# A hybrid decoder layer on 8 cores: who weighs the probabilities of two attention branches

## The chip, the cores and the metric

The kernel is one program that runs on all 8 cores of one Trainium2 chip. Each core computes 128 of the 1024 rows of the output, and no core waits for another. The metric is the device time in microseconds of the slowest core; lower is better. Below, PE is TensorE, DVE is VectorE, ACT is ScalarE, and POOL (GpSimd) and SP (SyncE) keep their names of the profile.

## The reference, cut to what matters

One decoder layer for x of 1 x 1024 x 1024 in float32. Of its parts the change touches only the sparse attention: 16 heads of 64, with three branches whose outputs are weighed by gates and added.

```python
def _masked_softmax(s, mask):
    s = jnp.where(mask, s, NEG)
    m = jnp.max(s, axis=-1, keepdims=True)
    p = jnp.exp(s - m) * mask
    return p / jnp.maximum(jnp.sum(p, axis=-1, keepdims=True), 1e-30)

# for each block of 128 queries
o_cmp = p_cmp @ v_cmp      # compressed branch: 63 block summaries (64 columns in the kernel)
o_sel = p_sel @ v_sel      # selected branch: here all 1024 keys under the causal mask
o_win = p_win @ v_win      # local branch: a window of 512, 640 columns in the kernel
o = gb[..., 0:1] * o_cmp + gb[..., 1:2] * o_sel + gb[..., 2:3] * o_win
```

Around it the layer has an input norm, one combined projection, a four-head retention, gates that merge both mixers, an output projection and a SwiGLU network of 2816, all in float32 products.

## The kernel before, in words

Every float32 product is made of three products of rounded operands (`matmul3`, L329): high x high, low x high, high x low. So each weight block of 128 x 2048 needs a high part, written by ACT (L284, or in halves L290), and a low part, written by DVE (L327) or by GpSimd (L307, in halves L314). The blocks numbered 17 to 34 get their low part from GpSimd; from block 20 on this is done in two halves of 1024 columns, the first of which waits for both halves of the high part (`half_split_pool`, L309).

The order of every engine's work is written out by hand. Stage 1 makes keys, values and the retention's state, stage 2 the rest of the projections and the turned keys, stage 3 the attention, stage 4 the branch projections, the output projection and the feed-forward network. Engines meet in semaphores only, and each engine works its list in order.

Stage 3 has 64 steps, and its heads p = 0 to 15 go in pairs: `step(s)` gives head 2*(s//8) + s%2 and group s%8//2 of the four groups of key blocks. In each step PE turns up to four blocks of 128 probabilities (L1230, in the last group also the row weight of the selected branch, L1233), on even steps it makes half of the scores of a later head (L1206 to L1209), on odd steps the products with the values of two steps before (L1248), and then a share of the filler projections (L331 to L333). ACT copies the turned block rounded (L1302), and DVE subtracts that from it to get the low part (L1308). PE starts the turning of step s only when L1308 of step s-2 is done (L1227). ACT takes the exponentials (L1317) with the row maximum from DVE (L1406, L1408, L1409) and adds up the rows; PE makes a head's scores only when the exponentials of the head before have read the banks (L1215).

For each head DVE makes the weights of the three branches, `weights_dve` (L1411): the inverse of the row sum (L1417), then times the gate (L1422), both 128 x 1. Part 0 is the selected branch, part 1 the local and the compressed one. The selected branch is weighed after its product with the values (L1348). The other two are weighed in place before they are turned: `weigh_pool` (L1425) on GpSimd multiplies the 640 columns of the local branch and the 64 of the compressed one in `probs_win_cmp` by their row weights (L1431). PE waits for it before it turns groups 2 and 3 (L1225).

GpSimd's list in stage 3 (`stage3_pool`, L1434) is: low part of block 17; for heads 0 and 1 the low part of block 18 or 19, then the weighing; then by step: on s%4 = 1 the copy of a head's queries (L995), on s%8 = 3 the sum of a pair's output (L1366), on s%4 = 3 the weighing of the head `next_part(s-1)`, on s%8 = 6 the low part of the pair's output (L1371), once the retention's gating (L1114), and the halves of the low parts at the steps of `SPLIT_AT` (L1195).

DVE's list (`stage3_dve`, L1455) is: on odd steps `weights_dve` of the part whose exponentials were taken two steps before, then L1308 of the step, on even steps the maximum of a later part, on s%8 = 1 the sums of a pair (L1348, L1357), and the retention's statistics (L1007, L1093 to L1101) in the first ten steps. Heads 0 and 1 have their maximum and weights at the end of `stage2_dve` (L1080 to L1087).

Of the kernel before, what the change touches and what calls it, by code (L numbers as in the profile page):

```python
# [15 lines left out]
ALU = mybir.AluOpType  # L16
# [3 lines left out]
P = 128  # L20
# [75 lines left out]
def layer(nc, xt_d, x_d, w_d, const_d, rope_d, pad_d, gain_d, out_d):  # L96
    with ExitStack() as ctx:
        def sem(name):
            return ctx.enter_context(nc.semaphore(name))

        def tile(scope, name, shape, dt=F32):
            return scope.enter_context(nc.sbuf_tensor(name, [P, *shape], dt))
# [96 lines left out]
        rg = tile(sc3, "row_weight", [4, 3])  # L199
# [104 lines left out]
        def split_pool(pool, b):  # L304
            wait_hi(pool, b)
            hi, lo = split_of(b)
            nc.gpsimd.tensor_tensor(lo, raw_of(b), hi.bitcast(F32), ALU.subtract).then_inc(block_lo_pool, 1)  # L307
# [701 lines left out]
        def stage2_dve(dve):  # L1009
# [5 lines left out]
            for t, x in enumerate((kcs, vcs)):  # L1015
                pos = const[:, C_POS + 16 * t:C_POS + 16 * (t + 1)].rearrange("p (n r) -> p r n", n=2)
                for v in range(KV):
                    spare = x[0:64, v, :].rearrange("p (r e n) -> p r e n", e=2, n=CPITCH)[:, :, :, NCMP + 1:]
                    for e in range(2):
                        done = nc.vector.tensor_copy(spare[:, :, e, :], pos[64 * e:64 * e + 64])  # L1020
# [60 lines left out]
            max_dve(dve, 0, 1)  # L1081
            weights_dve(dve, 0, 0)
            weights_dve(dve, 0, 1)
            max_dve(dve, 1, 0)
            max_dve(dve, 1, 1)
            weights_dve(dve, 1, 0)
            weights_dve(dve, 1, 1)  # L1087

        def norm_stats_dve(dve):

            dve.wait_ge(bn, RH)
            for h in range(RH):
                nc.vector.bn_aggr(mv[:, h, :], bst[:, h, :]).then_inc(agg, 1)  # L1093
            dve.wait_ge(agg, RH)
            nc.vector.tensor_scalar(lnv[:, 0, :], mv[:, :, 1], EPS, None, ALU.add).then_inc(ln_ve, 1)
# [59 lines left out]
        att_c, att_w, att_p = sem("att_weight_steps"), sem("att_weights"), sem("att_probs_weighted")  # L1155
# [7 lines left out]
        BR = {"cmp": 0, "sel": 1, "win": 2}  # L1163
# [3 lines left out]
        STEPS = 4 * HEADS  # L1167
        O_BANK, F_BANK, T_BANK = 6, 7, 4

        def step(s):  # L1170

            return 2 * (s // 8) + s % 2, s % 8 // 2

        def turned_by(p, part):

            return 8 * (p // 2) + 4 * part + 3 + p % 2

        def next_part(s):

            return 2 * (s // 8) + 2 + s % 8 // 4, s % 4 // 2  # L1180
# [123 lines left out]
        def probs_dve(dve, s):  # L1304
            p, g = step(s)
            u, w = s // 2, len(GROUPS[g]) * P
            dve.wait_ge(pt_hi, s + 1)
            nc.vector.tensor_tensor(ptl[u % 2][:, s % 2, 0:w], ps[:, T_BANK + s % 2, 0:w],  # L1308
                                    pth[u % 2][:, s % 2, 0:w].bitcast(F32), ALU.subtract).then_inc(pt_lo, 1)

        def two_banks(b):
            return ps[:, b:b + 2, :].rearrange("p a n -> p (a n)")
# [89 lines left out]
        def max_dve(dve, p, part):  # L1402
            i = p % 2
            dve.wait_ge(att_s, 2 * p + part + 1)
            if part == 0:
                nc.vector.reduce_max(nm[:, i, 1:2], two_banks(0), AX.X, negate=True).then_inc(att_nm, 1)  # L1406
            else:
                nc.vector.reduce_max(nm[:, i, 2:3], two_banks(2)[:, 0:NWIN * P], AX.X, negate=True)  # L1408
                nc.vector.reduce_max(nm[:, i, 0:1], ps[:, 3, P:P + DH], AX.X, negate=True).then_inc(att_nm, 1)  # L1409

        def weights_dve(dve, p, part):  # L1411

            i = p % 2
            branches = (1,) if part == 0 else (2, 0)
            for n, b in enumerate(branches):
                dve.wait_ge(att_exp, 3 * p + 1 + part + n)
                nc.vector.reciprocal(li[:, i, b:b + 1], ls[:, i, b:b + 1]).then_inc(att_c, 1)  # L1417
            if p >= 4:
                dve.wait_ge(att_t, turned_by(p - 4, 1))
            for n, b in enumerate(branches):  # L1420
                dve.wait_ge(att_c, 3 * p + 1 + part + n)
                nc.vector.tensor_scalar(rg[:, p % 4, b:b + 1], li[:, i, b:b + 1], 1e30, gates[:, 3 * p + b:3 * p + b + 1],  # L1422
                                        ALU.min, ALU.mult).then_inc(att_w, 1)

        def weigh_pool(pool, p):  # L1425

            pool.wait_ge(att_w, 3 * p + 3)
            for kind, at in (("win", slice(0, NWIN * P)), ("cmp", slice(NWIN * P, NWIN * P + DH))):
                x = Pw[:, p % 3, at]
                w = rg[:, p % 4, BR[kind]:BR[kind] + 1].to_broadcast([P, at.stop - at.start])  # L1430
                done = nc.gpsimd.tensor_tensor(x, x, w, ALU.mult)  # L1431
            done.then_inc(att_p, 1)

        def stage3_pool(pool):  # L1434
            pool.wait_ge(cmp_lo, 2)
            split_pool(pool, B_FILL + 1)
            for p in range(2):
                split_pool(pool, B_FILL + 2 + p)
                weigh_pool(pool, p)
            for s in range(STEPS):  # L1440
                if s % 4 == 1 and s // 4 + 4 < HEADS:
                    query_pool(pool, s // 4 + 4)
                if s % 8 == 3 and s >= 8:
                    pair_add(pool, nc.gpsimd, s // 8 - 1)
                if s % 4 == 3 and s + 6 < STEPS:
                    weigh_pool(pool, next_part(s - 1)[0])
                if s % 8 == 6 and s >= 8:
                    pair_lo(pool, nc.gpsimd, s // 8 - 1)
                if s == NORM_AT + RH:
                    norm_pool(pool)  # L1450
                for b in SPLIT_AT:
                    if s in (SPLIT_AT[b], SPLIT_AT[b] + 1):
                        half_split_pool(pool, b, s - SPLIT_AT[b])

        def stage3_dve(dve):  # L1455
            for s in range(STEPS):
                if s % 2 == 1 and s >= 3 and s - 2 + 8 <= STEPS:
                    weights_dve(dve, *next_part(s - 3))
                probs_dve(dve, s)
                if s % 2 == 0 and s + 8 < STEPS:  # L1460
                    max_dve(dve, *next_part(s))
                for b in DVE_HI:
                    if s == SPLIT_AT[b] - 1:
                        hi_dve(dve, b)
                if s % 8 == 1 and s >= 8:
                    pair_sum_dve(dve, s // 8 - 1)
                for i in range(2):
                    if s - 1 == TURN_AT[i]:
                        rows_dve(dve, i)
                if s in range(2, 2 + RH):  # L1470
                    stats_dve(dve, s - 2)
                if s == 2 + RH:
                    norm_stats_dve(dve)
                if s == NORM_AT + 1:
                    norm_dve(dve)
            pair_sum_dve(dve, HEADS // 2 - 1)
            pair_add(dve, nc.vector, HEADS // 2 - 1)
            pair_lo(dve, nc.vector, HEADS // 2 - 1)
# [462 lines left out]
```

## Time and profile before

| | |
|---|---|
| Median of 3 runs | 504.32 us (504.03 to 504.76) |
| Profiled execution | 505.94 us, span 504.1 us on its slowest core, core 4 |
| Spans of the 8 cores in it | 496.5 to 504.1 us |
| PE busy | 465.6 us (92% of the span) |
| DVE busy | 351.5 us (70%) |
| ACT busy | 310.7 us (62%) |
| GpSimd busy | 241.2 us (48%) |
| Stage 3 | about 233 to 369 us of the span |

Times of lines are of core 4 where no core is named. The span runs from the first to the last instruction; the rest of the execution's time lies around it. A busy share is an average over stages with different limits, so what a change is worth has to be read from the stage where it happens. "Granted clock" is the share of TensorE's full speed.

### The profile page before, as it was taken

What the parts mean: (1) busy time and instruction counts of PE and PEld (TensorE: products, weight loads), DVE (VectorE), ACT (ScalarE), POOL (GpSimd) and SP (SyncE); (2) the same over time, 40 slices, a digit from 0 to 9 for tenths busy, and PEclk for the clock granted to TensorE, in tenths of its full rate; (3) what the DMA queues carried; (4) which work ended last, traced back from release to release, by engine and by line L of the source; (5) the groups of instructions that cost most, each with busy time, mean ns of one, the idle gap of its engine ahead of it and who ended that gap; (6) DMA issues with size and microseconds to landing.
All of it is one profiled execution on the core that took longest, in us unless ns stands there. A gap on an engine that the chain in (4) does not pass through costs nothing.

```text
span 504.1 us, 6784 instructions; the slowest of 8 cores (496.5 to 504.1 us)
## 1 busy us (share of the span) xinstructions
PE 465.6 (92%) x2461; PEld 389.4 (77%) x2461; DVE 351.5 (70%) x522; ACT 310.7 (62%) x496; POOL 241.2 (48%) x223
## 2 busy tenths in 40 slices
PE   0988999999999989999979999999989699999995
PEld 0766888888887869998858888888775477888774
DVE  1658657456346978875775777677667799888784
ACT  2556343343225475777979788787775758666682
POOL 1249747446344318949496888585971300000000
PEclk9999999999999989999987999999999799999999
DMA  7966220220125599924221422444569999999971
GB/s 166 299 243 239 84 85 1 85 83 1 42 80 187 171 294 286 298 105 166 85 92 77 145 106 94 158 168 168 183 234 310 368 297 317 333 343 341 345 267 42
DMA packets 15617, 93.08 MB, mean 185 GB/s; under 512 B 2016, under 2 KB 2144, under 8 KB 6240
## 3 DMA queue, kind: packets, MB, share of 16 engines
q1 hardware_dynamic: 14400, 88.67, 52.1%
q0 software_dynamic: 1184, 3.98, 3.2%
q8 instruction: 20, 0.33, 0.3%
q14 instruction: 13, 0.11, 0.1%
HBM read 90.25 MB, written 0.52 MB: 180 GB/s over the span
## 4 chain that ended last, share of the span: by engine, by line
PE 55%; DVE 13%; DMA 12%; ACT 10%; issue 4%; POOL 3%; SPq 2%; DVEq 0%; ACTq 0%; POOLq 0%
PE ps L331 15%; PE ps L333 14%; PE ps L332 14%; DMA rope_tables<-rope 4%; DMA w_raw_ring<-weights 4%; DVE w_lo_ring L327 4%; DMA gain_rows<-gains 3%; PE ps L1248 2%; PE ps L1230 2%; ACT w_hi_ring L284 2%; DVE probs_T_lo_even L1308 2%; ACT w_hi_ring L290 2%; PE ps L1209 1%; PE ps L755 1%; DVE neg_max L1406 1%
## 5 line engine op out<-in xcount | busy, mean ns | idle before, releaser
L327 DVE TENSOR_TENSOR w_lo_ring<-w_raw_ring,w_hi_ring 128x2048 fp32r<-128x2048 f32 (+1 forms) x34 | 80.8, 2390 | 16.3 <-ACT w_hi_ring L284 16.2
L284 ACT ACTIVATE w_hi_ring<-w_raw_ring 128x2048 fp32r<-128x2048 f32 (+1 forms) x37 | 68.9, 1874 | 22.1 <-DMA w_raw_ring<-weights 22.1
L314 POOL TENSOR_TENSOR w_lo_ring<-w_raw_ring,w_hi_ring 128x1024 fp32r<-128x1024 f32 x30 | 71.3, 2390 | 0.9 <-ACT w_hi_ring L290 0.5
L331 PE MATMUL ps<-w_hi_ring,x_T_hi_odd 128*128 128x512 f32 (+2 forms) x172 | 65.6, 381 | 2.6 <-DVE w_lo_ring L327 2.6
L332 PE MATMUL ps<-w_hi_ring,x_T_lo_odd 128*128 128x512 f32 (+2 forms) x172 | 64.4, 375 | 0.0
L333 PE MATMUL ps<-w_lo_ring,x_T_hi_odd 128*128 128x512 f32 (+2 forms) x172 | 64.3, 374 | 0.0
L545 DVE SCALAR_TENSOR_TENSOR ret_state_pre<-ps,const_table,ret_state_pre 128x512 f32<-128x512 f32 x48 | 33.1, 751 | 30.2 <-PE ps L333 30.2
L331 PE MATMUL ps<-w_hi_ring,x_T_hi_even 128*128 128x512 f32 x64 | 25.6, 401 | 15.2 <-DVE w_lo_ring L561 13.3
L331 PEld LDWEIGHTS ps<-w_hi_ring,x_T_hi_odd 128*128 128x128 f32 x172 | 33.5, 195 | 8.0 <-DVE w_lo_ring L327 3.4
L1308 DVE TENSOR_TENSOR probs_T_lo_even<-ps,probs_T_hi_even 128x512 fp32r<-128x512 f32 x32 | 22.0, 686 | 24.0 <-ACT probs_T_hi_even L1302 24.0
L1431 POOL TENSOR_TENSOR probs_win_cmp<-probs_win_cmp,row_weight 128x640 f32<-128x640 f32 (+1 forms) x32 | 24.1, 776 | 29.7 <-DVE row_weight L1422 29.6
L331 PE MATMUL ps<-w_hi_ring,rows_T_hi 128*128 128x512 f32 x88 | 36.4, 414 | 1.8 <-DVE rows_T_lo L1523 1.4
L333 PEld LDWEIGHTS ps<-w_lo_ring,x_T_hi_odd 128*128 128x128 f32 x172 | 33.4, 194 | 5.8
L332 PEld LDWEIGHTS ps<-w_hi_ring,x_T_lo_odd 128*128 128x128 f32 x172 | 33.3, 194 | 4.6
L332 PE MATMUL ps<-w_hi_ring,rows_T_lo 128*128 128x512 f32 x88 | 35.1, 399 | 0.0
L333 PE MATMUL ps<-w_lo_ring,rows_T_hi 128*128 128x512 f32 x88 | 35.0, 398 | 0.0
L290 ACT ACTIVATE w_hi_ring<-w_raw_ring 128x1024 fp32r<-128x1024 f32 x30 | 31.7, 1060 | 1.9 <-DMA w_raw_ring<-weights 1.9
L1308 DVE TENSOR_TENSOR probs_T_lo_odd<-ps,probs_T_hi_odd 128x512 fp32r<-128x512 f32 (+1 forms) x32 | 17.6, 554 | 13.8 <-ACT probs_T_hi_odd L1302 13.7
L331 PEld LDWEIGHTS ps<-w_hi_ring,x_T_hi_even 128*128 128x128 f32 x64 | 12.3, 193 | 18.1 <-issue 13.3
L333 PE MATMUL ps<-w_lo_ring,x_T_hi_even 128*128 128x512 f32 x64 | 25.4, 397 | 0.0
L332 PE MATMUL ps<-w_hi_ring,x_T_lo_even 128*128 128x512 f32 x64 | 25.4, 397 | 0.0
L327 DVE TENSOR_TENSOR w_lo_last<-w_raw_last,w_hi_last 128x2048 fp32r<-128x2048 f32 x10 | 22.8, 2287 | 1.5 <-ACT w_hi_last L284 1.5
(333 smaller groups left out, 1346.8 us busy)
## 6 DMA issues: line engine op xcount, KB each, us to landing
w_raw_ring<-weights SPq DMA_DIRECT2D x51, 1024.0 KB, 7.4
w_raw_last<-weights SPq DMA_DIRECT2D x11, 1024.0 KB, 10.8
w_raw_late<-weights SPq DMA_DIRECT2D x6, 1024.0 KB, 10.6
x_rows<-x SPq DMA_DIRECT2D x8, 512.0 KB, 3.7
x_T_raw<-x_T SPq DMA_DIRECT2D x6, 512.0 KB, 4.6
w_raw_ring<-weights SPq DMA_DIRECT2D x4, 512.0 KB, 10.4
w_raw_more<-weights SPq DMA_DIRECT2D x2, 1024.0 KB, 9.4
gain_rows<-gains POOLq DMA_DIRECT2D x3, 512.0 KB, 9.1
```

Source lines behind the costliest of these rows:

```text
L284: nc.scalar.activation(split_of(b)[0], raw_of(b), ACT.Copy).then_inc(block_hi, 1)
L290: done = nc.scalar.activation(split_of(b)[0][:, at], raw_of(b)[:, at], ACT.Copy)
L314: done = nc.gpsimd.tensor_tensor(lo[:, at], raw_of(b)[:, at], hi[:, at].bitcast(F32), ALU.subtract)
L327: nc.vector.tensor_tensor(lo, raw_of(b), hi.bitcast(F32), ALU.subtract).then_inc(block_lo, 1)
L331: nc.tensor.matmul(out, xh_, wh_, start=first, stop=False)
L332: nc.tensor.matmul(out, xl_, wh_, start=False, stop=False)
L333: return nc.tensor.matmul(out, xh_, wl_, start=False, stop=last)
L545: nc.vector.scalar_tensor_tensor(out=G[:, f, :], in0=ps[:, 5 + i % 3, :], scalar=g, in1=G[:, f, :], op0=ALU.mult, op1=ALU.add).then_inc(g_ ...
L1230: mm = nc.tensor.transpose(ps[0:w, T_BANK + s % 2, j * P:(j + 1) * P], (Ps if kind == "sel" else Pw)[:, p % 3, kb * P:kb * P + w], ident)
L1248: mm = nc.tensor.matmul(ps[:, O_BANK, at].rearrange("p (a n) -> p a n", a=2), v, part[u % 2][0:w, :, j * P:(j + 1) * P], start=g in (0, 2) ...
L1308: nc.vector.tensor_tensor(ptl[u % 2][:, s % 2, 0:w], ps[:, T_BANK + s % 2, 0:w], pth[u % 2][:, s % 2, 0:w].bitcast(F32), ALU.subtract).the ...
L1431: done = nc.gpsimd.tensor_tensor(x, x, w, ALU.mult)
```

## The change

The weighing of the local and the compressed branch moves from GpSimd to DVE. The operation on GpSimd is a tensor_tensor with the row weight broadcast along the row; on DVE it is a tensor_scalar that takes the row weight as a scalar of its partition. Its place moves too. On GpSimd it stood behind the splits of the steps up to s%4 = 3; on DVE it stands directly behind the weights of part 1 of the same head, in front of L1308 of steps 5, 9, 13 and so on to 57, and for heads 0 and 1 at the end of stage 2. The wait for the row weights stays, now on DVE itself. GpSimd's list is otherwise as before, and so are the lists of PE, ACT and SP.

```diff
@@ stage2_dve
             weights_dve(dve, 0, 0)
             weights_dve(dve, 0, 1)
+            weigh_dve(dve, 0)
             max_dve(dve, 1, 0)
             max_dve(dve, 1, 1)
             weights_dve(dve, 1, 0)
             weights_dve(dve, 1, 1)
+            weigh_dve(dve, 1)
...
-        def weigh_pool(pool, p):
-            pool.wait_ge(att_w, 3 * p + 3)
+        def weigh_dve(dve, p):
+            dve.wait_ge(att_w, 3 * p + 3)
             for kind, at in (("win", slice(0, NWIN * P)), ("cmp", slice(NWIN * P, NWIN * P + DH))):
                 x = Pw[:, p % 3, at]
-                w = rg[:, p % 4, BR[kind]:BR[kind] + 1].to_broadcast([P, at.stop - at.start])
-                done = nc.gpsimd.tensor_tensor(x, x, w, ALU.mult)
+                done = nc.vector.tensor_scalar(x, x, rg[:, p % 4, BR[kind]:BR[kind] + 1], None, ALU.mult)
             done.then_inc(att_p, 1)
...
@@ stage3_pool
             for p in range(2):
                 split_pool(pool, B_FILL + 2 + p)
-                weigh_pool(pool, p)
...
-                if s % 4 == 3 and s + 6 < STEPS:
-                    weigh_pool(pool, next_part(s - 1)[0])
...
@@ stage3_dve
                 if s % 2 == 1 and s >= 3 and s - 2 + 8 <= STEPS:
                     weights_dve(dve, *next_part(s - 3))
+                    if next_part(s - 3)[1] == 1:
+                        weigh_dve(dve, next_part(s - 3)[0])
                 probs_dve(dve, s)
```

## Rows read from the trace of the kernel before

**Rows 1.** The page, part 1: engine, busy us, share of the span, instructions.

```profile
PE 465.6 (92%) x2461; PEld 389.4 (77%) x2461; DVE 351.5 (70%) x522; ACT 310.7 (62%) x496; POOL 241.2 (48%) x223
```

**Rows 2.** Busy time by stretch: stretch, length, busy us of each engine, granted clock, DMA share, GB/s.

```profile
258.00:266.00 8.00, 3.89 (x14) 2.81 (x15) 6.43 (x8) 5.30 (x11) 6.48 (x6) 0.66 0.20 57
...
266.00:274.00 8.00, 8.00 (x41) 7.13 (x40) 4.97 (x13) 6.76 (x17) 4.99 (x5) 0.70 0.19 78
...
282.00:290.00 8.00, 8.00 (x54) 7.09 (x53) 5.35 (x15) 6.75 (x16) 6.13 (x7) 1.00 0.31 103
```

**Rows 3.** Waits, 225 to 370 us: who waited for whom, total us, times, longest.

```profile
POOL probs_win_cmp L1431 <- DVE row_weight L1422: 29.6, 10, 8.2
...
PE ps L1230 <- DVE probs_T_lo_odd L1308: 4.3, 2, 2.4
```

**Rows 4.** Groups by line and shape, GpSimd, 226 to 369 us: busy us, mean ns, idle before.

```profile
L314 POOL TENSOR_TENSOR w_lo_ring<-w_raw_ring,w_hi_ring 128x1024 fp32r<-128x1024 f32 x30 | 71.3, 2390 | 0.9 <-ACT w_hi_ring L290 0.5
...
L1431 POOL TENSOR_TENSOR probs_win_cmp<-probs_win_cmp,row_weight 128x640 f32<-128x640 f32 x16 | 20.1, 1256 | 29.7 <-DVE row_weight L1422 29.6
```

**Rows 5.** Groups by line and shape, DVE, whole span.

```profile
L1030 DVE CAST masks_r<-const_table 128x128 fp32r<-128x128 f32 x1 | 0.2, 217 | 0.0
...
L1032 DVE CAST masks_r<-const_table 128x64 fp32r<-128x64 f32 x1 | 0.2, 186 | 0.0
...
L1070 DVE TENSOR_SCALAR gates<-gates,const_table 128x16 f32<-128x16 f32 x1 | 0.2, 240 | 0.0
```

**Rows 6.** Timeline, 247 to 265 us: start us, us, engine, line, operation, count.

```profile
248.07 7.13 POOL L314 TENSOR_TENSOR w_lo_ring<-w_raw_ring,w_hi_ring 128x1024 fp32r<-128x1024 f32 x3
...
259.16 4.67 POOL L314 TENSOR_TENSOR w_lo_ring<-w_raw_ring,w_hi_ring 128x1024 fp32r<-128x1024 f32 x2
...
264.03 0.45 POOL L1366 TENSOR_TENSOR att_y_T<-att_y_near,att_y_far 128x128 f32<-128x128 f32 x1
...
249.08 1.43 DVE L1095 TENSOR_SCALAR ret_ln<-ret_mean_var 128x4 f32<-128x4 f32 x1
...
260.59 3.91 DVE L1101 SCALAR_TENSOR_TENSOR ret_ln<-ret_mean_var,ret_ln 128x4 f32<-128x4 f32 x1
```

**Rows 7.** Timeline of core 0, 378 to 392 us, GpSimd, then DVE.

```profile
383.96 3.58 POOL L1783 TENSOR_TENSOR gain_rows<-gain_rows 128x1024 f32<-128x1024 f32 x1 [0.82 <-DMA gain_rows<-gains]
...
382.26 7.43 DVE L327 TENSOR_TENSOR w_lo_ring<-w_raw_ring,w_hi_ring 128x2048 fp32r<-128x2048 f32 x2
```

**Rows 8.** Timeline, 220 to 236 us, GpSimd, DVE, then PE.

```profile
221.60 9.16 POOL L307 TENSOR_TENSOR w_lo_ring<-w_raw_ring,w_hi_ring 128x2048 fp32r<-128x2048 f32 x2 [6.44 <-DVE cmp_v_hi_lo L1077]
...
232.17 4.60 POOL L307 TENSOR_TENSOR w_lo_ring<-w_raw_ring,w_hi_ring 128x2048 fp32r<-128x2048 f32 x1
...
227.26 0.34 DVE L1422 TENSOR_SCALAR row_weight<-row_sum_inv,gates 128x1 f32<-128x1 f32 x2
...
229.16 1.23 DVE L1406 TENSOR_REDUCE neg_max<-ps 128x1 f32<-128x1024 f32 x1 [1.57 <-PE ps L1209]
...
233.86 0.48 PE L1206 MATMUL ps<-sel_k_hi_twice,q_hi_lo 128*128 128x512 f32 x1
...
235.75 0.63 PE L1230 MATMUL ps<-const_table,probs_sel 128*128 128x128 f32 x4 [0.17 <-DVE probs_T_lo_even L1308]
```

**Rows 9.** Timeline, 241 to 248 us, DVE, ACT, then PE.

```profile
246.19 0.33 DVE L1422 TENSOR_SCALAR row_weight<-row_sum_inv,gates 128x1 f32<-128x1 f32 x2
...
241.41 2.01 ACT L290 ACTIVATE w_hi_ring<-w_raw_ring 128x1024 fp32r<-128x1024 f32 x2
...
247.27 0.41 PE L1230 MATMUL ps<-const_table,probs_win_cmp 128*128 128x128 f32 x2 [0.34 <-DVE probs_T_lo_even L1308]
```

**Rows 10.** Timeline, 356 to 361 us, ACT, DVE, then PE.

```profile
356.73 1.06 ACT L290 ACTIVATE w_hi_ring<-w_raw_ring 128x1024 fp32r<-128x1024 f32 x1
...
359.43 0.68 DVE L1308 TENSOR_TENSOR probs_T_lo_even<-ps,probs_T_hi_even 128x512 fp32r<-128x512 f32 x1
...
360.31 0.60 PE L1230 MATMUL ps<-const_table,probs_sel 128*128 128x128 f32 x4
```

## The prediction

> **What bounds the kernel now.** I read the page first, then the busy time by stretch, the waits between 225 and 370 us (the attention stage, where the changed lines run), and last the timelines of DVE and GpSimd side by side. The page shows PE busy 92% of the span against 70% for DVE and 48% for GpSimd [rows 1]. The stretches show that the attention stage is paced by PE alone for most of its length: in 282 to 290 us PE is busy for all of 8.00 us. Only around 258 to 266 us does it fall to 3.89 us, and there the granted clock is 0.66 [rows 2]. Of the waits of that stage the largest on PE itself is 4.3 us in two pieces, the longer 2.4, and both are waits for DVE's low parts of the turned probabilities; GpSimd waits 29.6 us in ten pieces for DVE's row weights [rows 3]. So GpSimd's weighing is late behind DVE, not ahead of PE: it gates nothing, because a head's weighed rows are turned only about 7 steps after they are ready. What PE does need from DVE, every step, is L1308 of two steps before. DVE's queue is what this change lengthens.
>
> **What goes.** 16 pairs on GpSimd, of which the local branch's took 1.26 us each and 20.1 in all [rows 4]; the compressed one's have a tenth of the columns. They hid beside PE, so their removal gives nothing by itself. But it alters when GpSimd runs its weight splits (L314, 2.39 us each half [rows 4]): today a finished high part waits in GpSimd's queue behind a weighing that waits for DVE; after the change the split starts as soon as ACT's high part ends.
>
> **What is added, alone.** 16 pairs on DVE. The trace has no 640-wide one-source operation from SBUF on DVE, so I bound it: the casts of 128 and 64 columns took 217 and 186 ns [rows 5], 0.48 ns per column, and 217 + 512 x 0.48 = 0.46 us for 640; a 16-wide tensor_scalar with a pointer scalar took 0.24 [rows 5], my value for the 64-wide one. Together 0.7 us. From the other side, at one column per cycle as in the 128x512 subtractions (0.68 us [rows 10]), the pair is 0.86 + 0.24 = 1.1 us. I take 0.7: it is a one-source operation as the casts are. Most steps have 0.8 to 2.5 us between L1308's end and PE's use of it, so this alone would stall PE at three heads only.
>
> **What is added by GpSimd's port.** This is the part that decides. DVE's L1095, a tensor_scalar of four columns, took 1.43 us, from 249.08 to 250.51, and GpSimd's split begun at 248.07 ended at about 250.45: DVE sat until that instruction was over, then went ahead of GpSimd's next one [rows 6]. Who is next goes by who asked first: on core 0 GpSimd's L1783, begun at 383.96, took 3.58 us, and the second of DVE's two L327, issued after it, ended only at 382.26 + 7.43 = 389.69, where two undisturbed ones take 4.6 [rows 7]. The 1-wide row weights did not wait beside a running split (0.34 us for two, beside the one of [rows 8]), but 640 and 64 columns are even and one-source like L1095. So I let the local-branch product wait for the running GpSimd instruction, and the compressed one, asked for last, for the next if it is queued.
>
> *Heads 0 and 1.* The row weights of head 0 end at 227.6. GpSimd runs two whole-block splits from 221.60 for 9.16 us, each 4.6, until 230.8 [rows 8]. The local product runs to 231.2. The third split, which stands at 232.17 today, is queued now and holds the port for its 4.60 us, to 235.8; the compressed product ends at 236.0. Behind it stands L1406 of head 1 (today 229.16, 1.23 us), so its maximum comes at 237.2 and ACT's exponential (1.1 us) at 238.4. PE needs that before its scores at 233.86. Then head 1's other maximum, exponential and weights (2.3 us), its own product (0.7) and L1308 (0.7) put the first low part at 242.1, where PE would take it at 235.75 [rows 8]: +6.4 us. If the compressed product gets in directly, it is 1.6.
>
> *Head 2.* The high part of one block ends at 242.4 [rows 9] and that of the next, read the same way, at 244.8, so GpSimd splits without a break from 242.4, changing instruction at 247.3 and, after the local product, at 250.2. DVE asks at 246.5, ends the two products at 247.8 and 250.4 and L1308 at 251.1. PE, which was already waiting for that L1308 when it started at 247.27 [rows 9], starts at 251.2: +3.9.
>
> *Later heads.* A split collides when ACT finishes a high part just ahead of the weighing. Against the order of the steps this holds for seven later heads, read in the same way: the delay of L1308 less the time PE has in hand. Head 3: +1.9. Head 4: +1.0. Head 5: 2.1 - 0.9 = +1.2. Head 6: 2.1 - 0.8 = +1.3 (for these two only the short cast of L995 is queued behind the split). Head 13: 2.8 - 1.5 = +1.3. Head 14: 2.2 - 0.1 = +2.1. Head 15, the last, in full: ACT's high part ends at 357.8, GpSimd's halves then run to 360.2 and, after the local product, 363.1; DVE, ready at 359.5, has both products by 363.3, 3.9 later than L1308 started today (359.43); it ended at 360.11 and PE took it at 360.31: +3.7 [rows 10]. Heads 7 to 12 weigh while GpSimd has no split, 0.7 us inside slack.
>
> *What goes with it.* L1101, a four-column operation with two SBUF inputs, took 3.91 us at 260.59, while GpSimd had two splits and two small ones to 264.48 [rows 6]; it made the 2.4 us wait of PE [rows 3]. With the splits earlier, GpSimd is idle there: -2.4.
>
> **The sum.** 6.4 + 3.9 + 1.9 + 1.0 + 1.2 + 1.3 + 1.3 + 2.1 + 3.7 - 2.4 = 20.4 us. PE is the pace-maker between these places, so stalls add. The clock is left at nothing: core 4 may lose some of its 0.66 stretch [rows 2], and the new pauses may bring others as long. The profiled execution took 505.94 for a span of 504.1; 504.1 + 20.4 + 1.8 = 526.3, and 1.8 is what lies around the span. The median of the runs shown, 504.32, is 1.6 below the profiled one: 524.7, **525 us**.
>
> The Trainium skill, "SBUF — State Buffer", section "Who interferes with whom", says that a DVE operation in a two-port mode and a GpSimd instruction exclude each other for the whole instruction, whoever issues first. L1095 agrees at 1.43 us; L1101 does not, as it sat through four instructions. By the page each wait ends with one instruction; by L1101 it need not.
>
> **Rivals.**
> *The compressed product is not overtaken.* It is issued just before the local one ends, and DVE might keep the port. For it: on DVE small neighbours follow each other without gaps. Against: rows 7. The terms become 1.6, 1.4, 0.5, 0.7, 0.9, 1.0, 1.3, 2.1, 1.3 less 2.4: 8.4 us, 512.7.
> *DVE is starved.* As L1101 did, each product waits for all that GpSimd has queued: heads 2, 3, 4 and 15 lose one more split each, some 2 us after slack: 8 us more, 533. Against: L1095 got in between two splits.
> *Faster.* The products run on DVE's own port, as the 1-wide ones do, for 0.7 to 1.1 us. Then only heads 2, 14 and 15, where PE has under 0.2 us in hand, cost about 0.7 each, 2.1 in all; the 2.4 of L1101 goes, and with it, if the clock fell again because of that pause, the stretch from 266 to 274 at 0.70, in which 8 x 0.30 = 2.4 us were lost [rows 2]. 504.3 + 2.1 - 2.4 - 2.4 = 501.6. The condition is that no wide one-source operation waits for GpSimd.
> The Trainium skill, "GPSIMD Engine Reference", section "4.1 Engine selection", sends elementwise work to VectorE, GpSimd being about 2 times slower on two inputs. By rows 4 and 5 the local product falls from 1.26 to an estimated 0.46 us, which supports this rival; it is a rule of durations, and PE waits for neither duration here.
> *No change.* The waits fall into slack, since DVE idles before many L1308: 504.3.
>
> **Chances.** Forecast 0.48; not overtaken 0.22; starved 0.12; faster 0.12; nothing 0.06. A measurement of this kernel tells about 0.2% from no change. Faster 0.12, same 0.05, slower 0.83. The range leaves out the last two cases and some of the starved one: 508 to 533, the price of the unknown order at the port.
>
> **What would show it.** In the changed trace: the 640-wide product's shortest duration near 0.46 us but its mean well above 1; long ones ending with a GpSimd L307 or L314; the 64-wide one up to 2.4 us and once 4.6; L1101 under 0.5 us; PE waiting for L1308 in the stretch 233 to 252 us by about 10 us, and at heads 14 and 15; GpSimd's busy time down by more than 20 us. I am wrong if the products' means equal their shortest, if the long ones end elsewhere than GpSimd's instructions, or if they are long and PE still does not wait.

## The result: 530.3 us, 25 us slower

The changed kernel took 530.3 us (median of 5 runs) against 504.8 for the kernel before in the same measurement: ratio 1.050, 95% interval 1.048 to 1.053, +25.5 us. Forecast were 525 and the range 508 to 533. The profiled execution has spans of 523.3 to 528.3 us. In some executions, whatever the kernel, the cores of one die show a lower granted clock and the time is longer: the ratios here and below leave these out, and for the last three kernels of the experiments, where nearly all were like that, they are taken from the spans of cores 0 to 3. Part 1 of the page of the kernel after, where [rows 1] stand for before:

```profile
PE 472.5 (89%) x2461; PEld 394.7 (75%) x2461; DVE 379.7 (72%) x554; ACT 311.5 (59%) x496; POOL 221.4 (42%) x191
```

DVE is busy 28.2 us more. Sixteen undisturbed pairs, at 0.71 us each (measured below), would add 11 us. So more than half of the addition is waiting, which the trace counts as busy time of the instruction that waits. The groups by line and shape of DVE, kernel after, core 4 (count, busy us, mean ns), show it in the products:

```profile
L1432 DVE TENSOR_SCALAR probs_win_cmp<-probs_win_cmp,row_weight 128x640 f32<-128x640 f32 x16 | 20.2, 1261 | 0.6
L1432 DVE TENSOR_SCALAR probs_win_cmp<-probs_win_cmp,row_weight 128x64 f32<-128x64 f32 x16 | 16.0, 997 | 0.0
```

One source line of both, kernel after, core 4 (ns shortest/median/longest):

```profile
L1432 DVE TENSOR_SCALAR probs_win_cmp<-probs_win_cmp,row_weight x32: 241/553/4569, 226.1 to 382.4; 128x640 f32<-128x640 f32 x16, 128x64 f32<-128x64 f32 x16
```

An undisturbed 640-wide product lasts 553 ns and an undisturbed 64-wide one 249, and they overlap: a pair is over in 0.71 us. But a 64-wide one took 4569 ns, 18 times as long, and the means, 1261 and 997 ns, are 2.3 and 4 times the undisturbed durations. The durations go by what GpSimd is doing. The timeline of heads 5 and 6, kernel after, core 4, GpSimd first, then DVE (start us, us):

```profile
282.49 2.37 POOL L314 TENSOR_TENSOR w_lo_ring<-w_raw_ring,w_hi_ring 128x1024 fp32r<-128x1024 f32 x1 [0.75 <-ACT w_hi_ring L290]
284.81 0.55 POOL L995 CAST q_hi_one<-q_hi_lo 64x128 fp32r<-64x128 f32 x1
285.33 2.35 POOL L314 TENSOR_TENSOR w_lo_ring<-w_raw_ring,w_hi_ring 128x1024 fp32r<-128x1024 f32 x1
...
284.03 3.71 DVE L1432 TENSOR_SCALAR probs_win_cmp<-probs_win_cmp,row_weight 128x640 f32<-128x640 f32 x2
287.66 0.68 DVE L1310 TENSOR_TENSOR probs_T_lo_even<-ps,probs_T_hi_even 128x512 fp32r<-128x512 f32 x1
```

The pair of head 5 is asked for at 284.03 and is over at 287.7, with the second split of GpSimd. The 640-wide one (1.19 us by its own record) waited for the end of the first split, the 64-wide one (2.60 us) through the short cast and the second split. L1310, which PE waits for, starts at 287.66. What PE does around it, kernel after, core 4:

```profile
283.94 0.66 PE L1232 MATMUL ps<-const_table,probs_sel 128*128 128x128 f32 x4
...
288.48 1.09 PE L1232 MATMUL ps<-const_table,probs_sel 128*128 128x128 f32 x4 [2.27 <-DVE probs_T_lo_even L1310]
...
291.18 0.41 PE L1250 MATMUL ps<-probs_T_lo_even,sel_v_hi_lo 128*128 128x256 f32 x1
...
296.90 0.28 PE L1250 MATMUL ps<-probs_T_hi_odd,sel_v_hi_lo 128*128 128x256 f32 x1
```

PE waits 2.27 us, and the same four turns then take 1.09 us in place of 0.66, a product of the same shape, 256 columns, 0.41 in place of 0.28. The pause costs twice: once as a wait, and once as slower matmuls behind it. In the busy time by stretch that is the column of the granted clock (the number before the DMA share). Before, core 4, the probabilities stage as a whole:

```profile
223.61:367.50 143.89, 136.31 (x828) 116.35 (x827) 99.78 (x255) 114.80 (x233) 113.29 (x90) 0.96 0.38 139
```

After, core 4, the same stage, with three of the six stretches of 8 us in which the clock was below 1.00:

```profile
222.06:390.64 168.58, 143.58 (x829) 120.73 (x827) 129.35 (x287) 115.28 (x233) 91.42 (x58) 0.94 0.34 119
...
250.00:258.00 8.00, 4.29 (x21) 3.83 (x20) 6.94 (x19) 4.82 (x12) 6.30 (x4) 0.79 0.00 0
...
274.00:282.00 8.00, 5.82 (x27) 4.74 (x27) 5.13 (x12) 6.32 (x16) 7.33 (x5) 0.79 0.05 17
...
290.00:298.00 8.00, 8.00 (x37) 7.10 (x38) 5.24 (x13) 5.01 (x10) 2.61 (x2) 0.68 0.00 0
```

"The stage" is from here on the time from the first maximum of head 0 to the last turn of local or compressed probabilities. It went from 143.9 to 168.6 us on core 4; as the median of 8 cores from 143.3 to 169.1, so it holds the whole loss. PE's busy time for the same matmuls rose from 136.3 to 143.6: of the 24.7 us, 7.3 are matmuls at the lower of the two clock levels, 17.4 are PE standing idle. And one thing was gained: the wait of L1101, as forecast, and that of L1095 with it. The four-column operations of the normalization, kernel after, timeline of core 4:

```profile
256.23 0.17 DVE L1097 TENSOR_SCALAR ret_ln<-ret_mean_var 128x4 f32<-128x4 f32 x1
...
268.63 0.16 DVE L1103 SCALAR_TENSOR_TENSOR ret_ln<-ret_mean_var,ret_ln 128x4 f32<-128x4 f32 x1
```

Before they took 1.43 and 3.91 us [rows 6].

Where PE loses what, read from the starts of its 64 turning steps, counted from head 0's first maximum, median of the cores, after less before (the product of head p stands in front of the low parts of step 4p - 3, so its part begins two steps behind that):

| part | forecast us | measured us |
|---|---|---|
| heads 0 and 1 | 6.4 | 5.2 |
| head 2 | 3.9 | 5.3 |
| head 3 | 1.9 | 0.1 |
| normalization (L1101 gone) | -2.4 | -5.1 |
| head 4 | 1.0 | 2.9 |
| head 5 | 1.2 | 5.5 |
| head 6 | 1.3 | 2.4 |
| heads 7 to 12 | 0 | 1.1 |
| head 13 | 1.3 | 2.1 |
| head 14 | 2.1 | 3.1 |
| head 15 | 3.7 | 3.0 |
| sum | 20.4 | 25.6 |

### The profile page after: what moved, and what is told of

Read it like the earlier page. It is cut to its first block, busy times and chain, and to the rows that moved or that the text cites. A ratio compares the mean times of both kernels' runs of the same rounds, so it can differ in the third digit from the quotient of the medians.

```text
span 528.3 us, 6784 instructions; the slowest of 8 cores (523.3 to 528.3 us)
## 1 busy us (share of the span) xinstructions
PE 472.5 (89%) x2461; PEld 394.7 (75%) x2461; DVE 379.7 (72%) x554; ACT 311.5 (59%) x496; POOL 221.4 (42%) x191
## 4 chain that ended last, share of the span: by engine, by line
PE 49%; DVE 19%; DMA 14%; ACT 9%; issue 4%; POOL 3%; SPq 2%; DVEq 0%; ACTq 0%; POOLq 0%
PE ps L331 13%; PE ps L333 12%; PE ps L332 12%; DMA w_raw_last<-weights 5%; DVE probs_win_cmp L1432 5%; DMA rope_tables<-rope 4%; DVE w_lo_ring L327 3%; DMA gain_rows<-gains 3%; PE ps L1232 3%; PE ps L1250 3%; DVE probs_T_lo_even L1310 2%; DVE neg_max L1408 2%; PE ps L755 1%; DMA w_raw_ring<-weights 1%; ACT probs_T_hi_even L1304 1%
## 5 line engine op out<-in xcount | busy, mean ns | idle before, releaser
L314 POOL TENSOR_TENSOR w_lo_ring<-w_raw_ring,w_hi_ring 128x1024 fp32r<-128x1024 f32 x30 | 71.6, 2401 | 62.4 <-ACT w_hi_ring L290 62.4
L327 DVE TENSOR_TENSOR w_lo_ring<-w_raw_ring,w_hi_ring 128x2048 fp32r<-128x2048 f32 (+1 forms) x34 | 79.2, 2344 | 13.1 <-ACT w_hi_ring L284 13.0
L1310 DVE TENSOR_TENSOR probs_T_lo_even<-ps,probs_T_hi_even 128x512 fp32r<-128x512 f32 x32 | 22.0, 686 | 27.6 <-ACT probs_T_hi_even L1304 27.6
L1432 DVE TENSOR_SCALAR probs_win_cmp<-probs_win_cmp,row_weight 128x640 f32<-128x640 f32 (+1 forms) x32 | 34.1, 1108 | 0.6
L1232 PE MATMUL ps<-const_table,probs_win_cmp 128*128 128x128 f32 x96 | 16.8, 286 | 13.7 <-DVE probs_T_lo_even L1310 12.2
L1232 PE MATMUL ps<-const_table,probs_sel 128*128 128x128 f32 x128 | 20.5, 287 | 9.3 <-DVE probs_T_lo_even L1310 5.6
L1232 PEld LDWEIGHTS ps<-const_table,probs_sel 128*128 128x128 f32 x128 | 16.3, 147 | 14.6 <-issue 7.2
```

The source lines that it names most:

```text
L314: done = nc.gpsimd.tensor_tensor(lo[:, at], raw_of(b)[:, at], hi[:, at].bitcast(F32), ALU.subtract)
L327: nc.vector.tensor_tensor(lo, raw_of(b), hi.bitcast(F32), ALU.subtract).then_inc(block_lo, 1)
L1232: mm = nc.tensor.transpose(ps[0:w, T_BANK + s % 2, j * P:(j + 1) * P], (Ps if kind == "sel" else Pw)[:, p % 3, kb * P:kb * P + w], ident)
L1432: done = nc.vector.tensor_scalar(x, x, rg[:, p % 4, BR[kind]:BR[kind] + 1], None, ALU.mult)
```

## The experiments

The port theory, so called after the way to SBUF that the two engines would share (the traces show the waits, not the way): DVE's tensor_scalar and scalar_tensor_tensor of four columns or more, from SBUF to SBUF, get to run only when GpSimd's running instruction is over, and at times only after several more. Not every wide DVE instruction is of this kind. In the changed kernel, core 4, the retention's statistics over 256 columns, also read from SBUF, took 0.42 us in the middle of a split (GpSimd, then DVE):

```profile
246.43 7.31 POOL L314 TENSOR_TENSOR w_lo_ring<-w_raw_ring,w_hi_ring 128x1024 fp32r<-128x1024 f32 x3 [13.03 <-ACT w_hi_ring L290]
...
249.56 0.42 DVE L1007 BATCH_NORM_STATS2 ret_bn<-ret_y 128x6 f32<-128x256 f32 x1
```

The experiments ran on other chips than the first result, on which the kernel before took 521.1 us (runs e1 to e4), 507.2 (e5 to e8) and 534.0 (e9 to e11), with lower clocks outside the stage (the kernel of run e2 was granted 0.94 to 0.95 over its span and 1.00 in the stage). So two things are compared. One is the ratio to the kernel before on the same chip. The other is the length of the stage against the 143.3 us of the first chip, the only one with a trace of the kernel before; that this carries over rests on the changed kernel, 169.1 us there and 169.7 on another chip. "Shift" is by how much a turning step of PE starts later than in the kernel before, counted from head 0's first maximum.

### Products in a form that does not wait

```diff
-done = nc.vector.tensor_scalar(x, x, rg[...], None, ALU.mult)
+done = nc.vector.tensor_scalar(x, x, rg[...], 0.0, ALU.mult, ALU.add,
+                               accum_out=wsum[...])
```

> DVE weighs, but by the form of tensor_scalar that also writes the row's sum, which I expect to use DVE's own port only; per head about 0.86 + 0.25 us and two short readings of the sum (some 1.3 us, against 0.80 us for the undisturbed pair after the change). Theory (DVE waits for GpSimd's instructions at their common port): no product longer than 1 us, whatever GpSimd does; heads 0 and 1 cost about 1 us, heads 2, 14 and 15 about 1.3 us each, the wait of L1101 is gone (-5): 505 us, 501 to 510. Rival (it is the work that now stands in front of L1308): 16 x 0.5 us more of it than after the change, 530 us or above. If products still take 2 us and end with GpSimd's splits, this form shares the port too and the run tells only that.

Measured: ratio 1.018 (1.015 to 1.021), the stage 10.7 us longer than before instead of 26 (10.4 by the shift of its last step). DVE by line and shape, this kernel, core 4:

```profile
L1433 DVE TENSOR_SCALAR_CACHE_REDUCE probs_win_cmp<-probs_win_cmp,row_weight 128x640 f32<-128x640 f32 x16 | 14.1, 880 | 0.6
L1433 DVE TENSOR_SCALAR_CACHE_REDUCE probs_win_cmp<-probs_win_cmp,row_weight 128x64 f32<-128x64 f32 x16 | 4.4, 275 | 0.0
```

The mean is now the duration in every head, 880 and 275 ns, also beside a running split. The product by itself is slower than the undisturbed one (1.08 us a pair against 0.71), and the kernel is 3% faster than the changed one. So most of the loss is in the waits, not in the work on DVE. But 5 us of what was left were something else. The timeline of the same kernel, core 4, GpSimd, then DVE:

```profile
246.42 7.01 POOL L315 TENSOR_TENSOR w_lo_ring<-w_raw_ring,w_hi_ring 128x1024 fp32r<-128x1024 f32 x3
253.36 0.30 POOL L996 CAST q_hi_one<-q_hi_lo 64x128 fp32r<-64x128 f32 x1
...
246.70 6.75 DVE L1098 TENSOR_SCALAR ret_ln<-ret_mean_var 128x4 f32<-128x4 f32 x1
```

L1098 is L1095 of before, the same four columns. It asks 0.28 us after a split has begun and gets to run when three of them are over, on every core. In the kernel before it got in after the first of three [rows 6].

### The same with one-column statistics

```diff
-nc.vector.tensor_scalar(lnv[:, 0, :], mv[:, :, 1], EPS, None, ALU.add)
+for h in range(RH):
+    nc.vector.tensor_scalar(lnv[:, 0, h:h + 1], mv[:, h, 1:2], EPS, None, ALU.add)
```

(and L1103 in the same way)

> The products in the accumulating form (880 ns in every head, no wait for the port), and the normalization's two small operations over four columns as one-column instructions as well. Port theory: in the run with the accumulating products alone the 4-column tensor_scalar waited 6.75 us through three splits and a cast of GpSimd, and PE's steps 9 to 11 were 5 us later than in the steps before them. With one-column instructions that wait goes, so the shift at steps 9 to 11 is under 2.5 us where it was 6 to 9, and the end of the stage is 10.4 - 4 = 6 to 7 us later than in the kernel before: ratio 1.018 - 0.008 = 1.010. Rival: the 5 us come from the longer products of heads 1 and 2 on DVE (2 x 0.6 us more, and the chain behind them) and the small operation only fills an idle time: then the shift at steps 9 to 11 stays at 6 to 9 us and the ratio at 1.018.

Measured: ratio 1.009 (1.006 to 1.013). The shift at PE's steps 9 to 11 fell from 6 to 9 us to 1.1, and the stage is 5.0 us longer than before. The wait of the small operation had cost 5 us. The busy time by stretch of this kernel, core 4, over the stage:

```profile
224.34:372.37 148.03, 135.14 (x828) 113.44 (x827) 112.28 (x325) 115.18 (x233) 89.48 (x58) 1.00 0.37 133
```

Without waits for the port the granted clock is 1.00 over the whole stage and PE's busy time is 135.1 us, near the 136.3 of before. The changed kernel on the same chip had a granted clock of 0.92 to 0.95 there. So the lower clock went with the pauses. The 5.0 us that stay are a net. The shift falls by 3.3 us between steps 12 and 13, where L1101 had held PE (the one-column form alone, below, gains 3 us there), so the products on DVE's chain cost about 8 us here, at 1.08 us a pair.

### GpSimd waits for the products

In front of the split or copy that stands where GpSimd weighed before, it now waits for DVE's product:

```diff
                 split_pool(pool, B_FILL + 2 + p)
+                pool.wait_ge(att_p, p + 1)
...
+                if s % 4 == 3 and s + 6 < STEPS:
+                    pool.wait_ge(att_p, next_part(s - 1)[0] + 1)
```

> The change as it is, but GpSimd waits for DVE's product at the places of its list where it weighed before, so its splits start no earlier than in the kernel before. Theory (collisions with splits): only the products of heads 0 and 3 still meet a running split; heads 0/1 +1.6, head 3 +1.9, heads 2, 14, 15 +0.8 each, L1101 waits as it did before: 511 us, 506 to 515. Rival (work in front of L1308, or the clock): DVE has the same work in the same place, 530 us.

Measured: ratio 1.004 (1.002 to 1.007), the stage 3.0 us longer (2.7 at its last step). DVE's products in this kernel, core 4, and who waited for them:

```profile
L1432 DVE TENSOR_SCALAR probs_win_cmp<-probs_win_cmp,row_weight x32: 241/402/2657, 228.1 to 361.4; 128x640 f32<-128x640 f32 x16, 128x64 f32<-128x64 f32 x16
...
  POOL w_lo_ring L314: 41.0, 10
```

GpSimd's splits now wait 41.0 us, in ten pieces, and still the stage is only 3.0 us longer: 23 of the 26 us are gone, with the same work on DVE. No 64-wide product took over 255 ns on any core. The 640-wide ones of heads 0 and 3 still met a split already running (2.66 and 2.38 us on core 4).

> DVE weighs, GpSimd waits for each product where it weighed itself before, and the two small operations of the normalization are one-column instructions. Port theory: the run with the waits alone was 2.7 us longer in the stage (ratio 1.0044), with the 4-column operations still waiting 2.42 and 0.51 us. Taking these away gives back 2 to 2.5 us: ratio 0.999 to 1.001, against 0.995 for the kernel before with one-column operations. So DVE's product with the port free is worth no gain here, even then. Rival (with the port free, the change is what its sizes say, 1.2 us less in GpSimd's list per head, and this is the first version that is faster than the kernel before with the same one-column edit): ratio under 0.993.

The two edits together: ratio 1.005 (1.003 to 1.007), the stage 3.0 us longer. The forecast of 0.999 to 1.001 missed: the narrow form gave nothing here. On core 4 it took away the wait of the small operation, and head 3's pair, asked for earlier, met a worse one (GpSimd, then DVE):

```profile
252.18 0.28 POOL L995 CAST q_hi_one<-q_hi_lo 64x128 fp32r<-64x128 f32 x1
252.44 2.37 POOL L314 TENSOR_TENSOR w_lo_ring<-w_raw_ring,w_hi_ring 128x1024 fp32r<-128x1024 f32 x1
...
252.18 3.14 DVE L1435 TENSOR_SCALAR probs_win_cmp<-probs_win_cmp,row_weight 128x640 f32<-128x640 f32 x2
```

Here the 640-wide product itself (2.98 us, and 2.98 to 3.01 on every core) was passed over by a split that stood behind the instruction it had met.

### The small operations alone

The kernel before, with L1095 and L1101 as four one-column tensor_scalars each.

> The kernel before with L1095 and L1101 (four columns, 1.43 and 3.91 us beside GpSimd's splits) written as four one-column tensor_scalars each, which do not wait for GpSimd. Theory: each group takes 0.6 us, PE's 2.4 us wait at step 13 goes, with part of the half-clock stretch after it: 500.5 us, 499 to 503. Rival (something else held PE there, or the four columns are late for another reason): 504.8 us.

Measured: ratio 0.995 (0.993 to 0.997), the stage 2.9 us shorter. This is faster than both kernels. The eight instructions take 143 to 214 ns each. The shift is 0 until step 12 and -3.1 at step 13, so what it gains lies at L1101, which took 3.91 us; L1095's 1.43 us gave nothing.

### One product in place of two

One product over all 704 columns, which leaves out the compressed branch's own weight, takes each head's second request away.

> One product of 704 columns in place of 640 and 64: leaves out that the compressed branch has a weight of its own. Takes the second wait for the port out of each head. Port theory: heads 0, 2, 5 and 6 have second waits of 4.3, 2.1, 2.4 and 2.8 us, of which 4 + 2 + 2 + 2 = 10 us were on the path, plus 0.25 us in some other heads; the stage ends 10 to 12 us earlier than with two products, a ratio of 1.05 - 0.021 = 1.027 to 1.032. The first wait, for the running instruction, stays: products of heads 0, 3, 4, 13, 14 and 15 still 1.7 to 2.7 us. Rival (a request is passed over however it comes, and the long ones are only where GpSimd's instructions stand back to back): the 704-wide product itself now takes 4 to 5 us in heads 0, 5 and 6, and the ratio stays over 1.04.

Measured: ratio 1.027 (1.023 to 1.030), the stage 13.8 us longer, and again 7 us of wait in the four-column operation (L1097). With one-column statistics:

> One product of 704 columns with the local branch's weight (leaves out that the compressed branch has a weight of its own), and the two small operations of the normalization as one-column instructions. In the run with one product alone the probabilities stage was 13.4 us longer than before, and the 4-column tensor_scalar waited 7.0 us for the port, 5 us of it in the shift of PE's steps 8 to 11. Port theory: this goes, and what is left is the first waits (3 to 4 us) and the product on DVE itself (5 us, as with the accumulating form): 8 to 9.5 us, ratio 1.016 to 1.020. With that the loss of 26 us has its parts: 5 product, 3 to 4 first waits, the rest second waits with the slower clock after them. Rival: the waits only move to the next instruction of DVE that can lose the port, and the stage stays 12 us or more longer: ratio over 1.023.

Measured: ratio 1.016, the stage 150.0 us, 6.7 longer than before. DVE's product in this kernel, core 0:

```profile
L1435 DVE TENSOR_SCALAR probs_win_cmp<-probs_win_cmp,row_weight x16: 585/1099/2791, 228.0 to 364.7; 128x704 f32<-128x704 f32 x16
```

704 columns undisturbed take 585 ns; half of the sixteen take 1.1 us or more. First waits and the product itself cost 6.7 us together, less than the 8 to 9.5 expected, and again net of what L1101 no longer costs. The longest, 2.79 us in head 3, asked 0.06 us before a split ended and was passed over by the next, so first requests are not safe either. By difference 19 of the 26 us hang on the second, 64-wide request, the slower matmuls behind its waits included. They can't be split further by these runs, since the forms differ in length.

### Heads 0 and 1 alone, and all but these

> Only heads 0 and 1 are weighed by DVE, the other fourteen by GpSimd as before. Theory: the 5 us by which PE's first steps came later after the change, and nothing else, L1101 waiting as before: 510 us, 508 to 512. Rival (all 16 products cost alike by their work): 2/16 of 25.5, 508 us; by the trace the two part: the first products take 2.6 and 4.6 us by the theory, 0.55 and 0.25 by the rival.

Measured: ratio 1.007 (1.004 to 1.010), the stage 3.3 us longer, not 5. The reason is in the trace itself, as the cores differ in one profiled execution of one program. Core 4, GpSimd, then DVE:

```profile
228.90 4.69 POOL L307 TENSOR_TENSOR w_lo_ring<-w_raw_ring,w_hi_ring 128x2048 fp32r<-128x2048 f32 x1 [0.31 <-ACT w_hi_ring L284]
...
226.27 2.83 DVE L1432 TENSOR_SCALAR probs_win_cmp<-probs_win_cmp,row_weight 128x640 f32<-128x640 f32 x2
```

The same kernel, core 5, GpSimd, then DVE:

```profile
219.79 13.94 POOL L307 TENSOR_TENSOR w_lo_ring<-w_raw_ring,w_hi_ring 128x2048 fp32r<-128x2048 f32 x3 [6.42 <-DVE cmp_v_hi_lo L1077]
...
225.94 7.84 DVE L1432 TENSOR_SCALAR probs_win_cmp<-probs_win_cmp,row_weight 128x640 f32<-128x640 f32 x2
```

On core 4 the third split was 0.31 us late, waiting for ACT, and the 64-wide product went through that gap in 0.24 us. On core 5 the three splits stood back to back and it took 4.55 us. The same holds for the others: on cores 0, 2 and 7 the gap was 0.76 us or more, and the 64-wide product asked before the third split began; on cores 1, 3 and 6 it was 0.22 us or less, and it asked too late. On cores 1, 3, 5 and 6 the first turn came 3.4 to 4.7 us later than before; on cores 0, 2, 4 and 7 it came 0 to 0.8 later. The same instructions cost 0 or 4 us by a few tenths of a us of chance.

> The complement of the run with heads 0 and 1 alone: GpSimd weighs heads 0 and 1, DVE heads 2 to 15. If the heads' costs add up, the shift is 0 up to PE's step 6 and 26 - 5.2 = 20 to 21 us at the end, ratio 1.040. The port theory has an exception to that: the waits hang on where GpSimd's splits stand when DVE asks. In the two runs where heads 0 and 1 were not delayed, the normalization's 4-column tensor_scalar met three splits in a row and waited 6.75 and 7.0 us, which cost 5 us; if it does so here, the end is 24 to 26 us, ratio 1.048, nearly as with all heads. Rival (the loss is power: fewer us only in proportion to the products left): 14/16 of 25.8 = 22.6 us, ratio 1.0445, without such a wait.

Measured: ratio 1.038, the stage 164.1 us, 20.8 longer. On cores 0 to 3 the shift is 0.0 up to step 6 and 4.9 at step 9. The 20.8 with the 5.2 of heads 0 and 1 make the 26 of the full change, so the heads add up; the long wait of the four-column operation did not occur (head 2's products came ahead of it).

### The product behind the cast

```diff
                 if s % 2 == 1 and s >= 3 and s - 2 + 8 <= STEPS:
                     weights_dve(dve, *next_part(s - 3))
-                    if next_part(s - 3)[1] == 1:
-                        weigh_dve(dve, next_part(s - 3)[0])
                 probs_dve(dve, s)
+                if s % 4 == 1 and s >= 5 and s - 2 + 8 <= STEPS:
+                    weigh_dve(dve, next_part(s - 3)[0])
```

> In heads 2 to 15 DVE casts the transposed probabilities of the step (the instruction that PE waits for next) first and weighs the next head behind it, in place of weighing first. Port theory: the wait comes from GpSimd's queued splits and not from the place in DVE's order; the cast of the same step is no longer late, but the reduction and the cast behind the product are, and PE needs the weighed probabilities soon after. A part of the loss goes, no more than 5 us: ratio 1.040 to 1.050 against 1.0488. Rival (order: what costs is that the product stands in front of the cast, and one step later nobody waits for it): over half of the 20 us of heads 2 to 15 goes, ratio under 1.030.

Measured: the stage 163.3 us, 20.0 longer, so 6 of 26 us gained, a little over the upper end of the port theory and far from the rival's half. The ratio is 1.038 on cores 0 to 3; over all eight cores, whose slowest set the time, the medians are 548.8 and 534.0 us, which is 1.028 and would be on the rival's side, so the stage has to decide here. The waits of this kernel, core 0, show who waits now:

```profile
ACT probs_win_cmp L1319 <- DVE neg_max L1411: 15.6, 10, 5.6
PEld ps L1250 <- DVE att_y_far L1359: 13.3, 5, 5.0
```

In the changed kernel the same two waits came to 5.8 and 4.0 us on core 0. Most of the wait has only moved to the next instructions in DVE's queue.

### The changed kernel again

> The changed kernel as it is, as the measure for the runs beside it. On the chip of the last runs the kernel before took 521.1 us instead of 504.8, with lower granted clocks outside stage 3. The port theory: what DVE loses to the port is about the same in us, so the ratio is 1.045 to 1.052 against 1.0502 on the first chip, and the probabilities stage is longer by 25 to 27 us than in the kernel before. If part of the loss were power or clock alone, it would change with the chip: a ratio under 1.04 or over 1.06.

Measured: ratio 1.049 (1.044 to 1.053), the stage 169.7 us, and the shift within 0.9 us of that of the first chip at every step. The loss belongs to the order of instructions, not to a chip.

## Why the prediction came out as it did

**What was right.** What bounds the kernel, and most of the mechanism: the wide product waits for GpSimd's running instruction, and in heads 0 and 2 the compressed one for the next. What does not hold is the rule of who is next (below, head 5). The form that does not wait and the run in which GpSimd waits show it from two sides. The size of the pair alone was right too: 0.71 us measured against 0.7, from 553 ns and 249 ns with their overlap. Of the signs that were named, these came: shortest 640-wide product 0.55 us by its own record (0.47 to the next one's start, where 0.46 was the estimate), mean 1.26; long ones ending with L307 or L314; L1101 at 0.16 us. GpSimd's busy time fell by 19.8 us, just short of the 20 named. The 64-wide ones reached 3.03 us where 2.4 was the bound, and once 4.57.

**The rivals.** "Not overtaken" (512.7) falls: the 64-wide product was overtaken in heads 0, 2, 5, 6 and on some cores 15. "Faster, on DVE's own port" falls with the long products of the result; the accumulating form of the first experiment does run like that. "No change" falls. "Starved" is half true: not for the 640-wide products, whose waits ended with the running instruction, but for the 64-wide ones of heads 5 and 6, for the four-column operation in two experiments, and in two others for head 3's 640- or 704-wide one.

**Heads 0 and 1: 6.4 forecast, 5.2 measured.** The chain came as written, with DVE's products at 226.07 and 228.65 and over at 233.2. PE's wait is shown for another engine, though. The waits between 226 and 262 us, kernel after, core 4:

```profile
ACT probs_sel L1319 <- DVE neg_max L1408: 7.0, 3, 6.1
...
PE ps L1232 <- ACT ret_y L915: 3.8, 1, 3.8
PE ps L1232 <- DVE probs_T_lo_even L1310: 3.7, 1, 3.7
```

The first is the maximum of head 1 behind the products. L915 stands behind the exponential that waited 6.1 us for it, and PE's first turn stands behind L915. The sign named for this, PE waiting about 10 us for the low parts between 233 and 252 us, was wrong: it had no such wait that ended there, and the one of 3.7 us, behind head 2's products, ended at 254.5.

**Head 5 (1.2 forecast, 5.5 measured) is the largest miss.** The term took it that behind the split only the short cast L995 was queued. The timeline of heads 5 and 6 above shows another split behind the cast. It is the other half of the same block: the first half starts only when both halves of the high part are there, so the second is always ready behind it. The trace of before has the same order, core 4:

```profile
279.63 2.37 POOL L314 TENSOR_TENSOR w_lo_ring<-w_raw_ring,w_hi_ring 128x1024 fp32r<-128x1024 f32 x1
281.96 0.28 POOL L995 CAST q_hi_one<-q_hi_lo 64x128 fp32r<-64x128 f32 x1
282.21 2.39 POOL L314 TENSOR_TENSOR w_lo_ring<-w_raw_ring,w_hi_ring 128x1024 fp32r<-128x1024 f32 x1
```

And the rule that who asked first is next did not hold. The 64-wide product asked at 285.14, during the cast; by the rule it goes ahead at 285.37, but the split went ahead and the product took 2.60 us. In head 6 it took 3.03. The slower matmuls came on top.

**Head 3** (1.9, measured 0.1) and **head 4** (1.0, measured 2.9) together hold: 2.9 forecast, 3.0 measured. That the places of the splits had shifted against the steps is a likely reason, and not shown; that the two errors cancel is luck.

**The clock, left at nothing, was the step that failed in sum.** The 20.4 us were to be all idle time of PE. On core 4 it stood idle 17.4 us more, 3 less than that, and was busy 7.3 us more for the same matmuls, a term that the sum did not have. Heads 2, 4, 5, 6 and 14 each lost 1 to 4 us more than their terms. The normalization gave back 5.1, not 2.4; the slow stretch of PE behind that wait [rows 2] is gone, which can account for the rest. Added up by themselves, the terms of the table are 11.6 us too low in some places and 6.4 too high in others. So that the sum came within 5 us is in part luck. Which part of a head's loss is idle time and which is clock depends on the pauses before it, so no head's share of the 7.3 us is given as shown.

**The Trainium skill's sentence on the port**, in "SBUF — State Buffer", section "Who interferes with whom" (the two exclude each other for the whole instruction, whoever came first), agrees with the 640-wide products of the changed kernel on core 4. It does not hold as an upper bound: 6.75 us through three splits, 3.03 through a cast, a split and a low part. The same section's remark that accumulating forms stay out of this agrees with the 880 ns.

## What to carry to other kernels

Before moving work from GpSimd to DVE, look at what GpSimd will do in that moment: a tensor_scalar from SBUF to SBUF (here of 4, 64, 640 and 704 columns, not of one) waits for GpSimd's running instruction and perhaps for the queue behind it, so 0.25 us of work can cost 4.5. Search the trace of before for small DVE instructions with long durations; here two of four columns told the story ahead, and writing them one column at a time was worth 0.5% where the move cost 5%. Where the work must go to DVE, an accumulating form or a wait on the GpSimd side, if that engine has time, keeps the port free; and count each pause of TensorE a second time for the clock behind it.

## What was not expected of the hardware

- Width alone does not make a DVE instruction wait: statistics over 256 columns from SBUF took 0.42 us beside a running split, a tensor_scalar of four columns up to 7.0.
- The product with accumulation took 880 ns for 640 columns, against 553 without, plus an 83 ns read of the accumulator, and never waited for GpSimd.
- A request of DVE can be passed over by several GpSimd instructions in a row: 6.75 us through three splits of 2.4 us. The same operation in the kernel before got in after the first. It asked 1.0 us after the split's start there and 0.28 here; that alone does not decide. The 64-wide products asked about 0.3 us after a start too, and in heads 0, 2 and 3 got in behind that instruction. And L1101 before asked 1.4 us after a split's start [rows 6] and was passed over by three instructions behind it. The rule stays open.
- A gap of 0.31 us between two GpSimd instructions was enough for a 64-wide product to run; gaps of 0.22 and 0.10 us were not.
- After the 2.27 us pause of PE before 288.48, the 256-column matmuls took 0.41 us in place of 0.28 for some 3 us and more, at the lower of the two clock levels (granted clock 0.68 from 290 to 298 us).
